# A last matrix product in three token passes over resident weights, with the final norm one pass behind

## The chip, the cores and the metric

One core of a Trainium2 chip runs one decoder layer. The metric is the device time of one execution in microseconds (us). TensorE multiplies, VectorE and ScalarE move and scale, GpSimd helps, SyncE (SP) issues the DMA transfers between HBM and the on-chip memory SBUF. Products land in PSUM, eight banks of 512 fp32 columns on 128 partitions.

## The reference

All arithmetic is fp32. There are 1024 prompt tokens and 8 sample tokens, 1032 rows `x` of width 1024. The layer mixes tokens, attends over a memory, and ends so:

```python
        a, bgate = jnp.split(rmsnorm(x, g_ffn[l]) @ w_ffn_in[l], 2, axis=-1)
        x = x + (jax.nn.silu(a) * bgate) @ w_ffn_out[l]
    return rmsnorm(x, g_final), jnp.stack(new_h), jnp.stack(new_p)
```

where `rmsnorm(x, g)` is `x * rsqrt(mean(x*x) + 1e-6) * g` over the width. `w_ffn_out` is 2816 x 1024. The rows of the result go out as `y_prompt` and `y_sample`; the states and the memory's keys and values are further outputs.

## The kernel before

Activations lie with the width on the partitions: 8 blocks of 128 channels by 1032 tokens, cut into three chunks of 344 tokens (`CH`). An fp32 product is made of three single-pass products: every operand is rounded into a `hi` part and a rest `lo`, and a block of a chunk takes hi x hi, hi x lo and lo x hi (L1472 to L1474).

The kernel runs through phases, each a product whose weights come in stripes of 128 output channels. A stripe goes through the same steps in every phase. SP loads it into one of two buffers `raw` (`load_stripe`, L409). ScalarE rounds it into `w_hi` (`split_hi`, L714) when TensorE has let go of that buffer. VectorE subtracts, `w_lo = raw - w_hi` (`split_lo`, L1020). TensorE then multiplies the stripe with chunk 0, 1 and 2 into PSUM banks 0, 1 and 2. The engines run their own programs and meet only through semaphores: `mm_done` counts finished chunks, `evac` chunks read out of PSUM, `hi_made` and `lo_made` split stripes.

The feed-forward part takes the hidden width in three groups of 8, 8 and 6 blocks. `in16` makes the last six blocks of hidden activations, `s_hi` and `s_lo`. The last phase, `down16`, multiplies them with the last 768 rows of `w_ffn_out`: 8 stripes, 3 chunks each, 18 matmuls a chunk. VectorE adds each chunk to `acc`, the sum over all groups with the residual (`ffn_down`, L1428), and subtracts for the next stripe after the first chunk of the present one (L1436), two chunks ahead of its use. GpSimd squares each chunk and sums it into `sqfin` (`final_squares`, L622 and L625).

When the last chunk is in `acc`, the end follows (L1454 to L1462 on VectorE, L1803 to L1823 on TensorE, L998 to L1007 on ScalarE, L513 to L519 on SP). TensorE transposes blocks of 128 tokens into PSUM, eight 128 x 128 transposes a block (`turn_y`, L1810), and sums the squares over the channels with 18 matmuls of one column (L1819). ScalarE makes the factors `fac` by Ln and Exp (L1001, L1006). VectorE multiplies each of the nine token blocks by factor and gain into one of three buffers `ytok` (L1461), and SP stores it (L517). A buffer is used again when its store has landed.

Of the kernel before, what the change touches and what calls it, by code (L numbers as in the profile page):

```python
# [34 lines left out]
P = 128  # L35
# [3 lines left out]
NS = 8  # L39
# [20 lines left out]
Y_BANKS = (3, 5, 0)  # L60
# [24 lines left out]
def hybrid_layer(nc, t):  # L85
# [7 lines left out]
    with ExitStack() as ctx:  # L93
# [130 lines left out]
        gfin = put("gfin", [P, D], at=r3 + Z + 2 * CH * 4)  # L224
        ytok = [put(f"ytok{n}", [P, D], at=r0 + 4096 * n) for n in range(3)]
# [12 lines left out]
        raw_in = [sem(f"raw_in{s}") for s in range(2)]  # L238
        gain_on = sem("gain_on")
# [8 lines left out]
        x_in = [sem(f"x_in{n}") for n in range(9)]  # L248
# [44 lines left out]
        new_out = [sem(f"new_out{s}") for s in range(4)]  # L293
# [67 lines left out]
        y_turned = sem("y_turned")  # L361
        yfac = sem("yfac")
# [4 lines left out]
        y_out = [sem(f"y_out{s}") for s in range(3)]  # L367
# [33 lines left out]
        def _(sp):  # L401
# [30 lines left out]
            for p in phases:  # L432
# [60 lines left out]
                if p is phases[-1]:  # L493
                    sp.dma_start(gfin[:, :], t["g_final"].unsqueeze(0).to_broadcast([P, D])).then_inc(gfin_in, 16)
# [18 lines left out]
            for n in range(9):  # L513
                rows = P if n < 8 else NS
                sp.wait_ge(y_made, n + 1)
                dst = t["y_prompt"][0, n * P:(n + 1) * P, :] if n < 8 else t["y_sample"].rearrange("b o d -> (b o) d")
                sp.dma_start(dst, ytok[n % 3][0:rows, :]).then_inc(y_out[n % 3], 16)  # L517
            for n in range(3):
                sp.wait_ge(y_out[n], 16 * 3)  # L519
            for n in range(4):  # L520
                sp.wait_ge(new_out[n], 16 * 2)
# [24 lines left out]
        def _(pool):  # L546
# [63 lines left out]
            def final_squares():  # L610

                pool.wait_ge(s_made, 3 * FB)
                pool.memset(sqfin[:, :], 0.0).then_inc(fsq_added, 1)

                def body(i, last):
                    for s in range(2):
                        for c in range(NC):
                            e = 6 * i + 3 * s + c
                            a = acc[:, bass.ds(2 * i + s, 1), c * CH:(c + 1) * CH].squeeze(1)
                            pool.wait_ge(evac, p.done + e + 1)  # L620
                            pool.wait_ge(fsq_added, e + 1)
                            pool.tensor_tensor(fp[:, c % 2, :], a, a, ALU.mult).then_inc(fsq_made, 1)  # L622
                            pool.wait_ge(fsq_made, e + 1)
                            cc = sqfin[:, c * CH:(c + 1) * CH]
                            pool.tensor_tensor(cc, cc, fp[:, c % 2, :], ALU.add).then_inc(fsq_added, 1)  # L625
                pairs(pool, p, body)
# [79 lines left out]
        def _(act):  # L706
# [259 lines left out]

            for p in phases[2:]:
# [30 lines left out]
            act.preload_act_table_set(LN_EXP)  # L998
            act.wait_ge(fsum, 1)
            for rows, cols in ((P, slice(0, 8)), (NS, slice(8, 9))):  # L1000
                last = act.activation(fac[0:rows, cols], bank[7][0:rows, cols], ACT.Ln, scale=1.0 / D,  # L1001
                                      bias=eps[0:rows, 0:1])
            last.then_inc(yfac, 1)
            act.wait_ge(yfac, 1)
            for rows, cols in ((P, slice(0, 8)), (NS, slice(8, 9))):
                last = act.activation(fac[0:rows, cols], fac[0:rows, cols], ACT.Exp, scale=-0.5)  # L1006
            last.then_inc(yfac, 1)  # L1007
# [3 lines left out]
        def _(dve):  # L1011
# [426 lines left out]

            for p in phases[2:]:
# [10 lines left out]
                elif p.name.startswith("in"):  # L1450
                    ffn_in(p)
                else:
                    ffn_down(p)
            dve.wait_ge(gfin_in, 16)  # L1454
            dve.wait_ge(yfac, 2)
            for n in range(9):
                rows = P if n < 8 else NS
                dve.wait_ge(y_turned, n + 1)
                if n >= 3:
                    dve.wait_ge(y_out[n % 3], 16 * (n // 3))  # L1460
                dve.scalar_tensor_tensor(ytok[n % 3][0:rows, :], wide(Y_BANKS[n % 3])[0:rows, :],  # L1461
                                         fac[0:rows, n:n + 1], gfin[0:rows, :], ALU.mult, ALU.mult).then_inc(y_made, 1)  # L1462
# [3 lines left out]
        def _(pe):  # L1466
# [308 lines left out]

            for p in phases[2:]:
# [19 lines left out]
                elif p.name.startswith("in"):  # L1796
                    product(p, x_hi, x_lo, norm_sums(2) if p.name == "in0" else None)
                else:
# [3 lines left out]

            pe.wait_ge(evac, phases[-1].done + 8 * NC)  # L1803

            def turn_y(n):
                rows = P if n < 8 else NS
                if n >= 3:
                    pe.wait_ge(y_made, n - 2)
                for k in range(KB):
                    last = pe.transpose(wide(Y_BANKS[n % 3])[0:rows, k * P:(k + 1) * P],  # L1810
                                        acc[:, k, n * P:n * P + rows], ident[:, :])
                last.then_inc(y_turned, 1)

            turn_y(0)
            turn_y(1)
            pe.wait_ge(fsq_added, 8 * NC + 1)
            for n in range(9):
                rows = P if n < 8 else NS
                last = pe.matmul(bank[7][0:rows, n:n + 1], sqfin[:, n * P:n * P + rows], ones[:, 0:1],  # L1819
                                 start=True, stop=True)  # L1820
            last.then_inc(fsum, 1)
            for n in range(2, 9):
                turn_y(n)  # L1823
# [27 lines left out]
```

## Time and profile before

| | us |
|---|---|
| median of 3 runs | 1575.87 (1574.88 to 1577.63) |
| span of the profiled execution | 1574.0 |
| `down16` on TensorE, first to last matmul's start | 1486.06 to 1553.85 |
| from the last matmul's start to the end of the span | 20.2 |

The page gives the span from the first to the last instruction of one profiled execution and no other time of that execution; the runs' times are taken around it. The profile names engines PE (TensorE), DVE (VectorE), ACT (ScalarE), POOL (GpSimd), SP; a trailing q is an engine's own instruction queue, PEld a weight load. The busy time of a matmul in the profile includes its latency, so two that follow one another overlap: the distance between starts is what one costs in a stream.

### The profile page before, as it was taken

The numbers are of one execution on the slowest core, as the hardware profiler recorded it, in microseconds if no ns is written. First come the engines' busy times: TensorE is split into PE (matmuls) and PEld (weight loads), VectorE is DVE, ScalarE is ACT, GpSimd is POOL, SyncE is SP. The second block draws the span as 40 slices with busy tenths as digits, with TensorE's granted clock in tenths as the row PEclk, the third lists the DMA queues.
The fourth block names the chain that finished last, engine by engine and source line by source line (L and its number), as shares of the span: only waits on it lengthen the run. The fifth ranks groups of instructions, "written<-read, shape, count | busy, mean of one in ns | idle before, by whom it ended". The sixth has DMA issues, their size and how long they took to land.

```text
span 1574.0 us, 25337 instructions
## 1 busy us (share of the span) xinstructions
PE 1531.5 (97%) x9837; PEld 1481.7 (94%) x9837; DVE 753.2 (48%) x1294; ACT 322.8 (21%) x474; POOL 365.7 (23%) x325
## 2 busy tenths in 40 slices
PE   7999999979999998999999999999999999999998
PEld 7999999949999997769999999999999999999997
DVE  5222656587753255446764544433445322344434
ACT  4023333371021122321121111101111110111110
POOL 2110211154541053004541110001111000111163
PEclk8999999999999999999999999999999999999999
DMA  5111100321121276331111111111111111111112
GB/s 162 45 49 41 40 27 27 83 77 41 41 80 40 81 247 206 102 98 38 43 43 51 48 45 40 54 40 54 40 53 40 54 41 54 40 48 59 41 40 107
DMA packets 154993, 100.84 MB, mean 64 GB/s; under 512 B 9502, under 2 KB 147742, under 8 KB 154941
## 3 DMA queue, kind: packets, MB, share of 16 engines
q1 hardware_dynamic: 154949, 100.24, 21.0%
q8 instruction: 29, 0.48, 0.1%
q14 instruction: 15, 0.12, 0.0%
HBM read 91.50 MB, written 8.96 MB: 64 GB/s over the span
## 4 chain that ended last, share of the span: by engine, by line
PE 83%; DVE 2%; issue 2%; POOL 1%; ACT 1%; DMA 1%; POOLq 0%; DVEq 0%; ACTq 0%
PE pm L1472 24%; PE pm L1474 24%; PE pm L1473 24%; PE pm L1734 2%; PE pm L1745 2%; PE pm L1716 2%; POOL w_lo L638 1%; PE pm L1541 1%; PE pm L1553 1%; PE pm L1579 0%; PE pm L1555 0%; PE pm L1538 0%; PE pm L1724 0%; DVE ytok L1461 0%; PE pm L1598 0%
## 5 line engine op out<-in xcount | busy, mean ns | idle before, releaser
L1472 PE MATMUL pm<-x_hi,w_hi 128*128 128x344 f32 x1728 | 556.1, 322 | 0.2 <-DVE proj L1054 0.2
L1473 PE MATMUL pm<-x_lo,w_hi 128*128 128x344 f32 x1728 | 552.1, 320 | 0.0
L1474 PE MATMUL pm<-x_hi,w_lo 128*128 128x344 f32 x1728 | 552.1, 320 | 0.0
L1472 PEld LDWEIGHTS pm<-x_hi,w_hi 128*128 128x128 f32 x1728 | 324.9, 188 | 1.7 <-issue 0.5
L1473 PEld LDWEIGHTS pm<-x_lo,w_hi 128*128 128x128 f32 x1728 | 324.9, 188 | 0.2
L1474 PEld LDWEIGHTS pm<-x_hi,w_lo 128*128 128x128 f32 x1728 | 325.0, 188 | 0.0
L714 ACT ACTIVATE w_hi<-raw 128x1024 fp32r<-128x1024 f32 x128 | 135.7, 1060 | 879.2 <-PE pm L1474 765.6
L575 POOL TENSOR_TENSOR raw<-raw,gains 128x1024 f32<-128x1024 f32 x72 | 138.0, 1918 | 718.0 <-DMA raw<-in_w_ffn_in 563.6
L1472 PE MATMUL pm<-s_hi,w_hi 128*128 128x344 f32 x528 | 168.9, 320 | 0.0
L1474 PE MATMUL pm<-s_hi,w_lo 128*128 128x344 f32 x528 | 168.7, 320 | 0.0
L1473 PE MATMUL pm<-s_lo,w_hi 128*128 128x344 f32 x528 | 168.5, 319 | 0.0
L1020 DVE TENSOR_TENSOR w_lo<-raw,w_hi 128x1024 fp32r<-128x1024 f32 x112 | 148.3, 1324 | 7.9 <-ACT w_hi L714 7.9
L1474 PEld LDWEIGHTS pm<-s_hi,w_lo 128*128 128x128 f32 x528 | 99.2, 188 | 0.0
L1473 PEld LDWEIGHTS pm<-s_lo,w_hi 128*128 128x128 f32 x528 | 99.2, 188 | 0.0
L1472 PEld LDWEIGHTS pm<-s_hi,w_hi 128*128 128x128 f32 x528 | 99.2, 188 | 0.0
L1054 DVE TENSOR_TENSOR fa<-pm,rb 128x344 f32<-128x344 f32 x66 | 34.0, 516 | 135.8 <-PE pm L1474 132.4
L1054 DVE TENSOR_TENSOR fp<-pm,rb 128x344 f32<-128x344 f32 x66 | 34.1, 516 | 114.6 <-PE pm L1474 114.6
L1054 DVE TENSOR_TENSOR proj<-pm,rb 128x344 f32 (+1 forms) x60 | 30.7, 514 | 116.1 <-PE pm L1474 116.1
L1428 DVE TENSOR_TENSOR acc<-pm,acc 128x344 f32 (+1 forms) x48 | 24.8, 516 | 113.8 <-PE pm L1474 113.8
L1472 PE MATMUL pm<-y_hi,w_hi 128*128 128x344 f32 x192 | 61.5, 320 | 0.7 <-issue 0.7
L1472 PE MATMUL pm<-o_hi,w_hi 128*128 128x344 f32 x192 | 61.6, 321 | 0.0
L1474 PE MATMUL pm<-o_hi,w_lo 128*128 128x344 f32 x192 | 61.4, 320 | 0.0
(246 smaller groups left out, 1983.4 us busy)
## 6 DMA issues: line engine op xcount, KB each, us to landing
raw<-in_w_ffn_in SPq DMA_DIRECT2D x44, 512.0 KB, 3.8
raw<-in_w_in SPq DMA_DIRECT2D x20, 512.0 KB, 3.8
raw<-in_w_mem_kv SPq DMA_DIRECT2D x16, 512.0 KB, 4.4
kc<-in_cache_mem_k SPq DMA_DIRECT2D x16, 512.0 KB, 4.7
vc<-in_cache_mem_v SPq DMA_DIRECT2D x16, 512.0 KB, 4.0
raw<-in_w_ffn_out SPq DMA_DIRECT2D x16, 512.0 KB, 3.6
xt<-in_x_prompt SPq DMA_DIRECT2D x8, 512.0 KB, 6.1
raw<-in_w_out SPq DMA_DIRECT2D x8, 512.0 KB, 3.5
```

What stands on the lines that cost most here:

```text
L575: pool.tensor_tensor(raw[:, s, :, :], raw[:, s, :, :], g, ALU.mult).then_inc(gain_on, 1)
L638: pool.tensor_tensor(w_lo[n[2]][:, :, :], raw[:, n[2], :, :], w_hi[n[2]][:, :, :].bitcast(F32), ALU.subtract).then_inc(lo_made, 1)
L714: act.activation(w_hi[s][:, :, :], raw[:, s, :, :], ACT.Copy).then_inc(hi_made, 1)
L1020: dve.tensor_tensor(w_lo[s][:, :, :], raw[:, s, :, :], w_hi[s][:, :, :].bitcast(F32), ALU.subtract).then_inc(lo_made, 1)
L1054: dve.tensor_tensor(dst, bank[c][:, 0:CH], rb[:, c * CH:(c + 1) * CH], ALU.mult).then_inc(evac, 1)
L1428: dve.tensor_tensor(a, bank[c][:, 0:CH], add, ALU.add).then_inc(evac, 1)
L1472: pe.matmul(out, w_hi[s][:, k, :], hi[:, k, x0:x0 + cols], start=(k == 0), stop=False)
L1473: pe.matmul(out, w_hi[s][:, k, :], lo[:, k, x0:x0 + cols], start=False, stop=False)
L1474: last = pe.matmul(out, w_lo[s][:, k, :], hi[:, k, x0:x0 + cols], start=False, stop=(k == kb - 1))
L1716: last = pe.matmul(wide(0)[:, h * XD:(h + 1) * XD], qs[:, 2 * h + d, :], kvT[:, 2 * h + d, :], start=(d == 0), stop=(d == 1))
L1734: last = pe.matmul(wide(4)[:, (2 * h + d) * P:(2 * h + d + 1) * P], vnat[:, a, h * XD + d * P:h * XD + (d + 1) * P], prT[:, 2 * h + a, :], ...
L1745: last = pe.matmul(bank[6 + d][0:NS * H, :], spz[:, s, :], vc[s][:, d * 512:(d + 1) * 512], start=False, stop=stop and s == 1)
```

## The change

The last phase gets code of its own on every engine. The loop order of `down16` turns round: TensorE runs through all eight stripes for tokens 0 to 343, then for the next 344, then for the rest, in three passes of eight chunks. The split weights of all stripes stay: stripes 0 and 1 in the old buffers, 2 to 7 in new ones over memory that `in16` read last (`x_hi`, `x_lo`), so that their splits wait for its end. Two further raw buffers take stripes 4 and 5. Chunk e goes to bank e % 3.

ScalarE multiplies every finished chunk by the final gain, now a value per partition, into `yt`; the gain is loaded as 128 x 8 values instead of 128 copies of the row. One pass later TensorE sums the squares of that third (`square_rows`) after the pass's second chunk and transposes its three token blocks of 128, 128 and 88 rows (`turn_y`) after the fourth to sixth; ScalarE makes the third's factors, VectorE scales a block after the fifth to seventh chunk, and SP stores it. After the last pass come only the last third's transposes, sums, factors, three blocks (two scaled by VectorE, one by ScalarE) and their stores. The square of the very last chunk is made by ScalarE. There are four `ytok` buffers, and the loops of the phase are unrolled.

The diff, cut to its core:

```diff
-Y_BANKS = (3, 5, 0)
+Y_BANKS = (3, 5)
+TAIL = ((0, P), (P, P), (2 * P, CH - 2 * P))
...
+        wf_hi, wf_lo = ([put(f"wf_{x}{j}", [P, fb_last, P], F32R, at=f0_ + (6 * n + j - 2) * fb_last * P * 4)
+                         for j in range(2, 8)] for n, x in enumerate(("hi", "lo")))
+        f0_ += 12 * fb_last * P * 4
+        rawx = [put(f"rawx{n}", [P, fb_last, P], at=f0_ + n * fb_last * P * 4) for n in range(2)]
+        f0_ += 2 * fb_last * P * 4
+        yt = [put(f"yt{n}", [P, KB, CH], at=f0_ + n * KB * CH * 4) for n in range(2)]
...
+                    load_stripe(p, 0, 0)
+                    load_stripe(p, 0, 1)
+                    for j in range(2, 8):
+                        if j in (4, 5):
+                            sp.wait_ge(mm_done, p.done)
+                        else:
+                            sp.wait_ge(lo_made, p.first + {2: 1, 3: 2, 6: 3, 7: 4}[j])
+                        v, off, step, extra = stripe_src(p, 0, 0)
+                        sp.dma_start(fraw[j], v[:, :, j * P:(j + 1) * P]).then_inc(
+                            rawx_in[j - 4] if j in (4, 5) else raw_in[j % 2], 16)
+                    continue
...
+            for q in range(9):
+                c, (off, rows) = q // 3, TAIL[q % 3]
+                tok = c * CH + off
+                if q == 7:
+                    sp.wait_ge(yt_made, 8 * NC + 1)
+                else:
+                    sp.wait_ge(y_made, min(q, 7) + 1)
+                if q < 8:
+                    sp.dma_start(t["y_prompt"][0, tok:tok + rows, :], ytok[q % 4][0:rows, :]).then_inc(y_out[q % 4], 16)
+                else:
+                    sp.dma_start(t["y_prompt"][0, tok:TP, :], ytok[0][0:TP - tok, :]).then_inc(y_out[0], 16)
+                    sp.dma_start(t["y_sample"].rearrange("b o d -> (b o) d"),
+                                 ytok[0][TP - tok:rows, :]).then_inc(y_out[1], 16)
...
+                for c in range(NC):
+                    cc = sqfin[:, c * CH:(c + 1) * CH]
+                    for j in range(8 if c < NC - 1 else 7):
+                        pool.wait_ge(evac, p.done + 8 * c + j + 1)
+                        pool.wait_ge(fsq_added, n + 1)
+                        a = acc[:, j, c * CH:(c + 1) * CH]
+                        pool.tensor_tensor(fp[:, n % 2, :], a, a, ALU.mult).then_inc(fsq_made, 1)
+                        n += 1
+                        pool.wait_ge(fsq_made, n)
+                        pool.tensor_tensor(cc, cc, fp[:, (n - 1) % 2, :], ALU.add).then_inc(fsq_added, 1)
...
+            def last_hi(j):
+                p = phases[-1]
+                if j in (4, 5):
+                    act.wait_ge(rawx_in[j - 4], 16)
+                else:
+                    act.wait_ge(raw_in[j % 2], p.first * 8 + {2: 32, 3: 32, 6: 48, 7: 48}[j])
+                act.wait_ge(mm_done, p.done)
+                act.activation(fw_hi[j][:, :, :], fraw[j], ACT.Copy).then_inc(hi_made, 1)
+
+            def factors_(c):
+                act.wait_ge(fsum, c + 1)
+                both = ((P, slice(3 * c, 3 * c + 2)), (TAIL[2][1], slice(3 * c + 2, 3 * c + 3)))
+                for rows, cols in both:
+                    last = act.activation(fac[0:rows, cols], bank[7][0:rows, cols], ACT.Ln, scale=1.0 / D,
+                                          bias=eps[0:rows, 0:1])
+                last.then_inc(yfac, 1)
...
+                elif p is phases[-1]:
+                    act.wait_ge(gfin_in, 16)
+                    act.preload_act_table_set(LN_EXP)
+                    for e in range(8 * NC):
+                        c, j = divmod(e, 8)
+                        if e + 1 < 8:
+                            if e == 0:
+                                split_next(p, 0, 0, False)
+                            else:
+                                last_hi(e + 1)
+
+                        act.wait_ge(evac, p.done + e + 1)
+                        a = acc[:, j, c * CH:(c + 1) * CH]
+                        if e == 8 * NC - 1:
+                            act.activation(sqlast[:, :], a, ACT.Square).then_inc(sqlast_made, 1)
+                        if c == 2 and j == 0:
+                            act.wait_ge(y_turned, 3)
+                        act.activation(yt[c % 2][:, j, :], a, ACT.Copy, scale=gfin[:, j:j + 1]).then_inc(yt_made, 1)
+                        if c and j == 3:
+                            factors_(c - 1)
+                    factors_(2)
+                    rows = TAIL[1][1]
+                    act.wait_ge(y_turned, 8)
+                    act.wait_ge(yfac, 6)
+                    act.wait_ge(y_out[3], NEW_STORES + 16)
+                    act.activation(ytok[3][0:rows, :], wide(5)[0:rows, :], ACT.Copy, scale=fac[0:rows, 7:8]).then_inc(yt_made, 1)
...
+            def last_rows(q):
+                rows = TAIL[q % 3][1]
+                dve.wait_ge(y_turned, q + 1)
+                dve.wait_ge(yfac, 2 * (q // 3) + 2)
+                if q >= 4:
+                    dve.wait_ge(y_out[q % 4], NEW_STORES + 16 * (q // 4))
+                bank_ = 0 if q == 8 else Y_BANKS[q % 2]
+                dve.tensor_scalar(ytok[q % 4][0:rows, :], wide(bank_)[0:rows, :], fac[0:rows, q:q + 1], None,
+                                  ALU.mult).then_inc(y_made, 1)
+
+            def last_down(p):
+                dve.wait_ge(acc_made, 8 * NC)
+                dve.wait_ge(evac, p.done)
+                for e in range(8 * NC):
+                    c, j = divmod(e, 8)
+                    a = acc[:, j, c * CH:(c + 1) * CH]
+                    dve.wait_ge(mm_done, p.done + e + 1)
+                    dve.tensor_tensor(a, bank[e % 3][:, 0:CH], a, ALU.add).then_inc(evac, 1)
+                    if e + 1 < 8:
+                        if e == 0:
+                            split_lo((p, 0, 1))
+                        else:
+                            dve.wait_ge(hi_made, p.first + e + 2)
+                            dve.tensor_tensor(fw_lo[e + 1][:, :, :], fraw[e + 1],
+                                              fw_hi[e + 1][:, :, :].bitcast(F32), ALU.subtract).then_inc(lo_made, 1)
+                    if c and j >= 4 and j < 7:
+                        last_rows(3 * (c - 1) + j - 4)
+                last_rows(6)
+                last_rows(8)
...
+            def turn_y(q, ks):
+                c, (off, rows) = q // 3, TAIL[q % 3]
+                out = wide(0 if q == 8 else Y_BANKS[q % 2])
+                for k in ks:
+                    pe.wait_ge(yt_made, 8 * c + k + 1)
+                    last = pe.transpose(out[0:rows, k * P:(k + 1) * P], yt[c % 2][:, k, off:off + rows], ident[:, :])
+                if ks[-1] == KB - 1:
+                    last.then_inc(y_turned, 1)
+
+            def square_rows(c):
+                pe.wait_ge(fsq_added, 8 * c + (9 if c < NC - 1 else 8))
+                if c:
+                    pe.wait_ge(yfac, 2 * c)
+                if c == NC - 1:
+                    pe.wait_ge(sqlast_made, 1)
+                for q in range(3 * c, 3 * c + 3):
+                    off, rows = TAIL[q % 3]
+                    last = pe.matmul(bank[7][0:rows, q:q + 1], sqfin[:, c * CH + off:c * CH + off + rows], ones[:, 0:1],
+                                     start=True, stop=(c < NC - 1))
+                    if c == NC - 1:
+                        last = pe.matmul(bank[7][0:rows, q:q + 1], sqlast[:, off:off + rows], ones[:, 0:1],
+                                         start=False, stop=True)
+                last.then_inc(fsum, 1)
+
+            def last_product(p):
+                pe.wait_ge(evac, p.done)
+                for e in range(8 * NC):
+                    c, j = divmod(e, 8)
+                    if c == 0:
+                        pe.wait_ge(lo_made, p.first + j + 1)
+                    if e >= 3:
+                        pe.wait_ge(evac, p.done + e - 2)
+                    for k in range(fb_last):
+                        cols = slice(c * CH, (c + 1) * CH)
+                        out = bank[e % 3][:, 0:CH]
+                        pe.matmul(out, fw_hi[j][:, k, :], s_hi[:, k, cols], start=(k == 0), stop=False)
+                        pe.matmul(out, fw_hi[j][:, k, :], s_lo[:, k, cols], start=False, stop=False)
+                        last = pe.matmul(out, fw_lo[j][:, k, :], s_hi[:, k, cols], start=False, stop=(k == fb_last - 1))
+                    last.then_inc(mm_done, 1)
+                    if c and j == 1:
+                        square_rows(c - 1)
+                    if c and 3 <= j <= 5:
+                        q = 3 * (c - 1) + j - 3
+                        if q >= 2:
+                            pe.wait_ge(y_made, q - 1)
+                        turn_y(q, range(KB))
+                pe.wait_ge(y_made, 5)
+                turn_y(6, range(KB - 1))
+                pe.wait_ge(y_made, 6)
+                turn_y(7, range(KB - 1))
+                pe.wait_ge(evac, p.done + 8 * NC - 1)
+                turn_y(8, range(KB - 1))
+                square_rows(NC - 1)
+                for q in range(6, 9):
+                    turn_y(q, [KB - 1])
```

## Rows read from the trace of the kernel before

**Rows 1.** The page's head: the span.

```profile
span 1574.0 us, 25337 instructions
```

**Rows 2.** Groups by line, last product: busy us, mean ns | idle before.

```profile
L1473 PE MATMUL pm<-s_lo,w_hi 128*128 128x344 f32 x138 | 44.1, 319 | 0.0
```

**Rows 3.** Timeline of PE: start us, us, instruction [idle before <- releaser].

```profile
1486.06 0.32 PE L1472 MATMUL pm<-s_hi,w_hi 128*128 128x344 f32 x1
...
1551.17 0.32 PE L1472 MATMUL pm<-s_hi,w_hi 128*128 128x344 f32 x1
...
1553.85 0.32 PE L1474 MATMUL pm<-s_hi,w_lo 128*128 128x344 f32 x1
1554.78 1.96 PE L1810 MATMUL pm<-ident,acc 128*128 128x128 f32 x16 [0.61 <-DVE acc L1428]
1556.61 2.07 PE L1819 MATMUL pm<-ones,sqfin 128*128 128x1 f32 x18
```

**Rows 4.** The chain that ended last: start us, us, what.

```profile
1554.21 0.53 DVE acc L1428
...
1556.74 1.95 PE pm L1819 x18
...
1558.72 0.41 ACT fac L1001 x2
...
1559.54 1.29 DVE ytok L1461
...
1560.85 2.70 DMA out_y_prompt<-ytok
```

**Rows 5.** Timeline of DVE at the start of the last product.

```profile
1486.26 0.52 DVE L1054 TENSOR_TENSOR fp<-pm,rb 128x344 f32<-128x344 f32 x1 [1.79 <-PE pm L1474]
...
1489.22 0.52 DVE L1428 TENSOR_TENSOR acc<-pm,acc 128x344 f32 x1 [0.96 <-PE pm L1474]
1489.65 1.22 DVE L1020 TENSOR_TENSOR w_lo<-raw,w_hi 128x1024 fp32r<-128x1024 f32 x1
```

**Rows 6.** Timeline of ACT there.

```profile
1486.26 1.06 ACT L714 ACTIVATE w_hi<-raw 128x1024 fp32r<-128x1024 f32 x1 [9.83 <-PE pm L1474]
```

**Rows 7.** The tile raw from 1490: time from issue to landing of its loads.

```profile
DMA to landing us min/median/max: 3.0/3.1/3.2
```

**Rows 8.** Timeline of SP, its loads for the last product.

```profile
1447.10 0.41 SPq L494 DMA_DIRECT2D gfin<-in_g_final  x1
1459.68 65.70 SPq L409 DMA_DIRECT2D raw<-in_w_ffn_out  x8
```

**Rows 9.** By source line, a like form elsewhere: ns min/median/max, first and last start.

```profile
L1357 DVE TENSOR_SCALAR o_hi<-pm x8: 1223/1224/1226, 635.2 to 713.2; 128x1024 f32 x7, 128x1024 fp32r<-128x1024 f32 x1
```

**Rows 10.** Timeline of POOL, the last chunk's square and sum.

```profile
1554.80 0.76 POOL L622 TENSOR_TENSOR fp<-acc 128x344 f32<-128x344 f32 x1 [1.06 <-DVE acc L1428]
1555.64 0.91 POOL L625 TENSOR_TENSOR sqfin<-sqfin,fp 128x344 f32<-128x344 f32 x1
```

**Rows 11.** Windows: busy us of five engines, granted clock, DMA share, GB/s.

```profile
1561.50:1562.00 0.50, 0.50 (x5) 0.50 (x3) 0.50 (x2) 0.00 (x0) 0.00 (x0) 0.50 0.62 246
1562.00:1562.50 0.50, 0.50 (x4) 0.50 (x4) 0.50 (x2) 0.00 (x0) 0.00 (x0) 0.50 0.99 401
...
1572.50:1573.00 0.50, 0.00 (x0) 0.00 (x0) 0.00 (x0) 0.00 (x0) 0.00 (x0) 0.50 0.53 82
```

**Rows 12.** Windows earlier: granted clock 1.00 is 2.4 GHz, 0.50 1.2.

```profile
164.00:168.00 4.00, 1.49 (x10) 1.21 (x8) 3.87 (x5) 1.13 (x3) 1.03 (x1) 0.98 0.00 0
168.00:170.00 2.00, 1.73 (x9) 1.73 (x9) 1.65 (x4) 2.00 (x4) 0.00 (x0) 0.50 0.00 0
...
346.00:358.00 12.00, 6.64 (x22) 3.28 (x21) 12.00 (x18) 10.59 (x18) 0.00 (x0) 1.00 0.00 0
```

**Rows 13.** Timeline of PE at the low clock.

```profile
170.33 0.49 PE L1473 MATMUL pm<-x_lo,w_hi 128*128 128x344 f32 x1
170.61 0.49 PE L1474 MATMUL pm<-x_hi,w_lo 128*128 128x344 f32 x1
```

More of the change, by code:

```diff
@@ L223, in hybrid_layer @@
         sqfin = put("sqfin", [P, T], at=r3)
-        gfin = put("gfin", [P, D], at=r3 + Z + 2 * CH * 4)
-        ytok = [put(f"ytok{n}", [P, D], at=r0 + 4096 * n) for n in range(3)]
+        gfin = put("gfin", [P, KB], at=r3 + Z + 2 * CH * 4)
+        sqlast = put("sqlast", [P, CH], at=r3 + Z + 2 * CH * 4 + 32)
+        y_at = (r0 + 6 * Z, r0 + 6 * Z + 4096, r0 + 14 * Z, r0 + 14 * Z + 4096)
+        ytok = [put(f"ytok{n}", [P, D], at=at) for n, at in enumerate(y_at)]
+        fb_last = GROUPS[-1][1]
+        f0_ = base
+        wf_hi, wf_lo = ([put(f"wf_{x}{j}", [P, fb_last, P], F32R, at=f0_ + (6 * n + j - 2) * fb_last * P * 4)
[4 more added lines that the diff above has]
+        yt = [put(f"yt{n}", [P, KB, CH], at=f0_ + n * KB * CH * 4) for n in range(2)]
+        assert f0_ + 2 * KB * CH * 4 <= base + 16 * Z
+        fw_hi, fw_lo = w_hi + wf_hi, w_lo + wf_lo
+        fraw = [raw[:, 0, 0:fb_last, :], raw[:, 1, 0:fb_last, :], raw[:, 0, 0:fb_last, :], raw[:, 1, 0:fb_last, :],
+                rawx[0][:, :, :], rawx[1][:, :, :], raw[:, 0, 0:fb_last, :], raw[:, 1, 0:fb_last, :]]
         xt = [put(f"xt{n}", [P, D], at=r0 + n * 4096) for n in range(9)]
@@ L238, in hybrid_layer @@
         raw_in = [sem(f"raw_in{s}") for s in range(2)]
+        rawx_in = [sem(f"rawx_in{n}") for n in range(2)]
         gain_on = sem("gain_on")
@@ L247, in hybrid_layer @@
         chain = sem("chain")
-        x_in = [sem(f"x_in{n}") for n in range(9)]
+        load_in = [sem(f"load_in{n}") for n in range(9)]
+        x_in, X_LOADS = load_in, 16
         x_turned = sem("x_turned")
@@ L292, in hybrid_layer @@
         new_read = sem("new_read")
-        new_out = [sem(f"new_out{s}") for s in range(4)]
+        out_done = [sem(f"out_done{s}") for s in range(4)]
+        new_out, y_out, NEW_STORES = out_done, out_done, 32
         o_all = sem("o_all")
@@ L361, in hybrid_layer @@
         y_turned = sem("y_turned")
+        yt_made = sem("yt_made")
+        sqlast_made = sem("sqlast_made")
         yfac = sem("yfac")
@@ L512, in _ @@
                             load_values(n, s)
[L513 to L519, printed above, removed]
+            for q in range(9):
[11 more added lines that the diff above has]
+                                 ytok[0][TP - tok:rows, :]).then_inc(y_out[1], 16)
             for n in range(4):
-                sp.wait_ge(new_out[n], 16 * 2)
+                sp.wait_ge(y_out[n], NEW_STORES + (48, 48, 32, 32)[n])
             sp.wait_ge(kn_out, 16)
@@ L613, in final_squares @@
                 pool.memset(sqfin[:, :], 0.0).then_inc(fsq_added, 1)
[L615 to L626, printed above, removed]
+                n = 0
+                for c in range(NC):
[8 more added lines that the diff above has]
+                        pool.tensor_tensor(cc, cc, fp[:, (n - 1) % 2, :], ALU.add).then_inc(fsq_added, 1)
             def split_kv():
@@ L965, in sample_softmax @@
                                bias=sst[:, 1:2], accum_out=sst[:, 2:3]).then_inc(sex, 1)
+            def last_hi(j):
[13 more added lines that the diff above has]
+                last.then_inc(yfac, 1)
+                act.wait_ge(yfac, 2 * c + 1)
+                for rows, cols in both:
+                    last = act.activation(fac[0:rows, cols], fac[0:rows, cols], ACT.Exp, scale=-0.5)
+                last.then_inc(yfac, 1)
             for p in phases[2:]:
@@ L994, in _ @@
                     pairs(act, p, body, peel=p.name == "in0")
+                elif p is phases[-1]:
[23 more added lines that the diff above has]
+                    act.activation(ytok[3][0:rows, :], wide(5)[0:rows, :], ACT.Copy, scale=fac[0:rows, 7:8]).then_inc(yt_made, 1)
                 else:
                     split_only(p)
[L998 to L1007, printed above, removed]
         @block.vector
@@ L1451, in _ @@
                     ffn_in(p)
+                elif p is phases[-1]:
+                    last_down(p)
                 else:
                     ffn_down(p)
[L1454 to L1462, printed above, removed]
         @block.tensor
@@ L1797, in _ @@
                     product(p, x_hi, x_lo, norm_sums(2) if p.name == "in0" else None)
+                elif p is phases[-1]:
+                    last_product(p)
                 else:
@@ L1801, in _ @@
                     product(p, s_hi, s_lo, lambda c: pe.wait_ge(s_made, 3 * (f0 + fb) - 2 + c), fb)
[L1803 to L1823, printed above, removed]
 INS = ["x_prompt", "x_sample", "mem_prompt", "state_hgrn", "state_pool", "cache_mem_k", "cache_mem_v", "g_mix",
```

4 lines of the change are left out of this document (2 added, 2 removed).

## The prediction

> **What bounds the kernel now.** I read the page's head first, a span of 1574.0 us [rows 1], then the groups of the last product: with 18 matmuls a chunk, TensorE's rows of that stretch have no idle time at all, as the one shown [rows 2]. So that product is bound by TensorE alone; the weight split that feeds it (ScalarE's rounding, VectorE's subtraction) lies beside it. The timeline of TensorE gives the pitch: the last chunk's first matmul starts at 1551.17 and its 18th at 1553.85, 2.68 / 17 = 0.157 us each, so a chunk is 2.83 us and the 24 chunks are 68 us [rows 3]. Then I read the chain that ended last. One pitch after the last matmul's start TensorE is free, at 1554.01, and the span ends at 1574.0: a tail of 20.0 us in which the sums, the factors, nine scaled token blocks and their stores follow one another, with VectorE and the stores carrying most of it [rows 4]. The change goes for this tail. What it must not disturb is the row with zero idle time.
>
> **The new pass order, stripe by stripe.** Before, a weight stripe serves three chunks, 8.5 us, and its successor is split meanwhile. After the change the first pass uses each stripe for one chunk, 2.83 us, so all eight stripes must be ready within 23 us. The order written for VectorE in the first pass is: wait for chunk e, evacuate it, then subtract for stripe e+1. TensorE's chunk e+1 waits for that subtraction. The two engines therefore alternate; the order of the program leaves nothing to hide the subtraction behind. One stall, from the rows: the evacuation starts 0.36 after the last matmul's start (1553.85 to 1554.21) [rows 3, 4]; the subtraction starts 0.43 after the evacuation (1489.22 to 1489.65) and takes 1.22 on 1024 columns [rows 5]; TensorE starts 0.04 after VectorE's end (1554.74 to 1554.78) [rows 3, 4], and I add 0.05 for its restart: 16 transposes took 1.83 there, 0.10 more than 16 at the 0.108 of the sums that follow, of which I take half [rows 3, 4]. Less the 0.157 that would have passed anyway: 0.36 + 0.43 + 1.22 + 0.04 + 0.05 - 0.16 = 1.94 us for stripe 1, which is still split over all 1024 columns. Stripes 2 to 7 have 768. That form is not in the trace. On this engine 344 columns take 0.52 and 1024 take 1.22 [rows 5], so a straight line gives 0.95; the stall is 1.67, and six are 10.0. The ends for the unknown form are 0.52 and 1.22 each, so 7.4 to 11.6 for the six.
>
> The product's start moves too. It used to begin at 1486.06, while VectorE had not read the preceding product's last chunk (1486.26 to 1486.78) [rows 3, 5]. Now it waits for every evacuation of that product: start at 1486.82 plus the restart, 0.8 us late. First pass: 0.8 + 1.95 + 10.0 = **12.8 us** of new TensorE idle time.
>
> What else could be late there? ScalarE rounds stripe e+1 after the copy of chunk e-1, one whole chunk ahead of VectorE, and takes 1.06 [rows 6]; stripe 1's rounding runs from 1486.26, three microseconds before it is needed. Loads land 3.1 after their issue [rows 7]. On SP, stripe 3 waits for stripe 1's subtraction, and stripes 4 and 5 queue behind that wait though their own buffers are free; yet stripe 3's own subtraction comes nearly two periods of 2.83 + 1.67 later, and 6 and 7 have more than that. The gain's load, now scattered, keeps its place, issued at 1447.10, 12 us ahead of the next load at 1459.68 [rows 8], and its reader, ScalarE, is not free before 1476 (idle 9.83 ahead of 1486.26) [rows 6]. I cost these at nothing; with the cover gone a late load would cost up to 3 us.
>
> **What moves into the product.** In passes two and three TensorE also turns the third behind it: 2 x 24 transposes. Sixteen take 1554.78 to 1556.61, 0.114 each [rows 3], so 5.5 us; the six small sums at 1.95 / 18 = 0.108 [rows 4] are 0.65. **6.1 us** that TensorE, the bound, must now do inside the product; in the old tail most of it ran beside VectorE and the stores. A wait stands in front of each transpose, but those are satisfied. No row shows such a train with waits; I take the plain 0.114, and as the upper end the 0.157 of a matmul of the product, 7.5 us instead of 5.5; a gain is excluded, since TensorE does these one after another. The other engines have room. VectorE does one evacuation (0.52) and one row block (1.22, the same form from the same memory [rows 9]) in a chunk of 2.83 or more, so TensorE's wait for the chunk three back is met. GpSimd's square and sum take 0.76 + 0.91 [rows 10], two chunks ahead of the sums that read them.
>
> **The new tail**, from TensorE free (old 1554.01): 21 transposes 2.4, six small sums 0.65. The last chunk's square and copy on ScalarE are done 0.72 + 2 x 1.06 = 2.85 after at the most [rows 4, 6], so they stay hidden. Sums to factors take 0.03 (1558.69 to 1558.72), factors to the first row block 0.82 (1558.72 to 1559.54) [rows 4], the row block 1.22 [rows 9]: the first store is issued at +5.2, where the old one came 1560.85 - 1554.01 = 6.8 after. ScalarE makes a second block meanwhile, which by its other work on 1024 columns takes about 1.06 [rows 6], and VectorE the third, ready at +6.4. Data of the old first store began to flow about 0.85 after its issue, and 512 KB took 1.3 us at 401 GB/s [rows 4, 11]. So 344 tokens of 4 KB, 1.41 MB, flow from +6.0 to +9.5. The old data ended some 1.4 us before the span did (82 GB/s over the half microsecond to 1573.0, a fifth of the full rate) [rows 11], so the new tail ends at **+10.9** against 20.0: **9.1 us** saved. Ends: 8 to 10, by whether the three stores flow without a break.
>
> Sum: 12.8 + 6.1 - 9.1 = **+9.8 us**. The profiled execution's span is 1574.0; the median of the runs shown, 1575.87, is 1.9 above it, which lies outside the span and stays. Forecast 1575.87 + 9.8 = **1585.7 us**, 0.6% slower.
>
> **Rivals.** (a) The clock falls in the first pass. It was granted at 1.2 GHz right after a stretch where TensorE was busy 1.49 of 4 us, but it stayed at 2.4 GHz over 346 to 358, with 6.64 of 12, that is 55% [rows 12]. The first pass is busy 2.83 of 4.5, 63%, nearer to the second row. At 1.2 GHz the pitch is 0.28 (170.33 to 170.61) [rows 13], 0.13 more for each of 144 matmuls: 18 us for the whole pass, some 9 if it swings. That gives 1595. The Trainium skill's "TensorE: Matmul & The Clock Gate", section "A second HAM failure mode: psum-queue depth-cycling", speaks for this rival: it says that frequent small pauses between groups of matmuls, each waiting on a PSUM buffer, made the clock swing between its two levels. By that rule the time would be the 1595; no stretch of this trace has this very rhythm.
>
> (b) On the other side: the stall isn't exposed, because the subtraction for the next stripe ends while the chunk before it still runs. Then 0.8 + 6.1 - 9.1 = -2.2, 1573.7 us. It decides at a stall of (9.1 - 6.1 - 0.8) / 7 = 0.3 us a stripe; below that the kernel isn't slower. For it speaks only that the copies of all eight stripes have memory of their own; against it, that VectorE's queue puts the evacuation first, and that evacuation alone lasts 0.52.
>
> (c) The change doesn't do what it says: the thirds don't follow behind, because a row block on VectorE delays the evacuations or TensorE waits for a copy, so that the tail stays long. If half of the saving were lost, +14.4, 1590. Against it: 0.52 + 1.22 in 2.83.
>
> **How the numbers follow.** Forecast 0.80, (a) 0.11, (b) 0.04, (c) 0.05. Low end: the six subtractions at 0.52 (-2.6), the tail at its best (-0.9), a fast set of runs (-0.6): 1581.6. High end: subtractions at 1.22 (+1.6), slow transposes (+2.0), a slow set of runs (+0.4): 1589.7. A difference under 0.2% (3.2 us) is about what a measurement of this kernel can't tell from no change. The forecast, (a) and (c) are all beyond it; (b) at 1573.7 lies within it, and a little of it beyond on the fast side. Faster 0.02, same 0.03, slower 0.95.
>
> **What would show it.** In the changed profile's first pass, seven waits of TensorE for VectorE's subtraction, 1.7 to 1.9 us each, about 12 in sum, where there were none; the last matmul of the product some 19 us later; transposes at 0.11 inside passes two and three; a tail of about 11 us after the last matmul. I am wrong if those waits are under half a microsecond, if the granted clock falls below full between the product's start and its ninth chunk, or if TensorE waits in passes two and three.

## The result, and the profile after

The changed kernel takes 1589.53 us in the median of four runs (1588.43 to 1591.88), the kernel before 1576.75 beside it (four runs): the ratio is 1.0088, 95% interval 1.0075 to 1.0101. The change makes the kernel slower, as forecast, but by 12.8 us and not by 9.8; scaled to the median shown before, 1575.87, it stands at 1589.74, just beyond the upper end of the stated range, 1589.7.

Executions differ by some microseconds in stages that the change leaves alone: over nine further profiles the last matmul of `in16` starts 1.4 us earlier to 5.5 us later than before. So traces are compared here from that matmul on. Two lengths carry the story: **the product**, from there to the start of the last matmul of `down16`, and **the tail**, from one pitch (0.157) later to the end of the span.

| | product | tail | sum, less that of before |
|---|---|---|---|
| before | 67.95 | 20.03 | |
| changed, first profile (`after`) | 89.37 | 11.72 | +13.1 |
| changed, second profile (`after_again`) | 87.88 | 11.72 | +11.6 |

The tail gave back 8.3 us. The product lost 20 to 21.4. The waits of the changed kernel, from 1488 on, name the loss (who waited <- for whom, line, us in total, times, longest; the rows of TensorE, PE, and of its weight loads, PEld, answer to the idle time of 0.0 in [rows 2]):

```profile
PEld pm L1906 <- DVE wf_lo L1534: 10.6, 6, 1.8
PE pm L1906 <- DVE wf_lo L1534: 8.8, 6, 1.5
...
PEld pm L1906 <- DVE w_lo L1092: 2.1, 1, 2.1
...
PE pm L1906 <- DVE w_lo L1092: 1.8, 1, 1.8
...
PEld pm L1906 <- DVE fp L1126: 0.9, 1, 0.9
PE pm L1906 <- DVE fp L1126: 0.6, 1, 0.6
```

Seven waits for VectorE's subtraction (`w_lo` once, `wf_lo` six times), one for the evacuation at the start, and none in passes two and three. The timeline of TensorE shows three of these eight gaps; they are read from start to start, since a matmul's busy time overlaps the next one's.

```profile
1488.88 0.32 PE L1569 MATMUL pm<-x_hi,w_lo 128*128 128x344 f32 x1
1489.81 0.43 PE L1906 MATMUL pm<-s_hi,w_hi 128*128 128x344 f32 x1 [0.61 <-DVE fp L1126]
...
1492.59 0.32 PE L1908 MATMUL pm<-s_hi,w_lo 128*128 128x344 f32 x1
1494.75 0.43 PE L1906 MATMUL pm<-s_hi,w_hi 128*128 128x344 f32 x1 [1.84 <-DVE w_lo L1092]
...
1495.92 0.49 PE L1906 MATMUL pm<-s_hi,w_hi 128*128 128x344 f32 x1
1496.21 0.49 PE L1907 MATMUL pm<-s_lo,w_hi 128*128 128x344 f32 x1
...
1503.64 0.32 PE L1908 MATMUL pm<-s_hi,wf_lo 128*128 128x344 f32 x1
1505.44 0.43 PE L1906 MATMUL pm<-s_hi,wf_hi 128*128 128x344 f32 x1 [1.47 <-DVE wf_lo L1534]
```

The gap at the start is 0.93, that of stripe 1 is 2.16, those of stripes 2 to 7 are 1.80 each. The rows at 1495.92 and 1496.21 lie 0.29 apart: there the clock was low, as its windows show (busy us of PE, PEld, DVE, ACT and POOL, then the granted clock, DMA share, GB/s):

```profile
1489.80:1495.60 5.80, 3.95 (x23) 3.67 (x24) 3.01 (x5) 1.88 (x3) 2.84 (x3) 1.00 0.01 1
1495.60:1499.00 3.40, 3.40 (x14) 3.40 (x13) 0.00 (x0) 0.00 (x0) 0.71 (x1) 0.50 0.96 272
1499.00:1526.00 27.00, 18.17 (x106) 16.44 (x106) 8.29 (x12) 7.18 (x11) 13.98 (x12) 1.00 0.14 40
1526.50:1578.40 51.90, 51.90 (x351) 51.75 (x350) 15.41 (x22) 10.58 (x24) 27.02 (x32) 1.00 0.13 49
```

One stretch of 3.4 us in the first pass ran at 1.2 GHz; the other six gaps left the clock at 2.4, and passes two and three are busy without a break. In the second profile of the same kernel the clock stayed full all through the first pass; that is the 1.49 us between the two products in the table.

VectorE's timeline in the first pass shows the order that makes a gap: evacuation, then subtraction, then a wait for the next chunk ([rows 5] is the old order's start).

```profile
1504.00 0.52 DVE L1528 TENSOR_TENSOR acc<-pm,acc 128x344 f32<-128x344 f32 x1 [3.19 <-PE pm L1908]
1504.43 0.95 DVE L1534 TENSOR_TENSOR wf_lo<-raw,wf_hi 128x768 fp32r<-128x768 f32 x1
1508.58 0.52 DVE L1528 TENSOR_TENSOR acc<-pm,acc 128x344 f32<-128x344 f32 x1 [3.20 <-PE pm L1908]
```

The subtraction at 1504.43 follows its evacuation without a wait, so the rounded stripe was there in time. Further down, the distance of evacuations gives the price of what moved into the product, against 2.83 for a plain chunk: 3.42 where three sums stand between, 3.71 where a block is turned.

```profile
1532.54 0.52 DVE L1528 TENSOR_TENSOR acc<-pm,acc 128x344 f32<-128x344 f32 x1 [2.31 <-PE pm L1908]
1535.96 0.52 DVE L1528 TENSOR_TENSOR acc<-pm,acc 128x344 f32<-128x344 f32 x1 [2.91 <-PE pm L1908]
1538.78 0.52 DVE L1528 TENSOR_TENSOR acc<-pm,acc 128x344 f32<-128x344 f32 x1 [2.30 <-PE pm L1908]
1542.49 0.52 DVE L1528 TENSOR_TENSOR acc<-pm,acc 128x344 f32<-128x344 f32 x1 [3.19 <-PE pm L1908]
```

And the tail, which answers to [rows 4]: 21 transposes, then the sums, then the last three transposes on TensorE; the factors let VectorE start at 1582.83; SP issues the stores.

```profile
1578.41 2.45 PE L1876 MATMUL pm<-ident,yt 128*128 128x128 f32 x21
1580.70 0.28 PE L1888 MATMUL pm<-ones,sqfin 128*128 128x1 f32 x2
1580.84 0.36 PE L1891 MATMUL pm<-ones,sqlast 128*128 128x1 f32 x2
...
1581.82 0.52 PE L1876 MATMUL pm<-ident,yt 128*128 128x128 f32 x3
```

```profile
1582.83 2.47 DVE L1518 TENSOR_SCALAR ytok<-pm,fac 128x1024 f32<-128x1024 f32 x2 [3.71 <-ACT fac L1021]
```

```profile
1584.14 0.81 SPq L552 DMA_DIRECT2D out_y_prompt<-ytok  x2
1585.33 0.45 SPq L554 DMA_DIRECT2D out_y_prompt<-ytok  x1
1585.82 1.12 SPq L555 DMA_DIRECT2D out_y_sample<-ytok  x1
```

### The profile page after: what moved, and what is told of

Same layout as the page of the kernel before. It is cut to its first block and busy times, and to the rows that moved or that the text cites. A ratio compares the mean times of both kernels' runs of the same rounds, so it can differ in the third digit from the quotient of the medians.

```text
span 1590.1 us, 25224 instructions
## 1 busy us (share of the span) xinstructions
PE 1534.4 (96%) x9843; PEld 1483.6 (93%) x9843; DVE 754.2 (47%) x1293; ACT 337.9 (21%) x508; POOL 364.8 (23%) x323
## 5 line engine op out<-in xcount | busy, mean ns | idle before, releaser
L750 ACT ACTIVATE w_hi<-raw 128x1024 fp32r<-128x1024 f32 x122 | 129.5, 1062 | 830.9 <-PE pm L1569 698.1
L1092 DVE TENSOR_TENSOR w_lo<-raw,w_hi 128x1024 fp32r<-128x1024 f32 x106 | 142.3, 1342 | 7.9 <-ACT w_hi L750 7.9
L1567 PE MATMUL pm<-s_hi,w_hi 128*128 128x344 f32 x384 | 122.9, 320 | 0.0
L1569 PE MATMUL pm<-s_hi,w_lo 128*128 128x344 f32 x384 | 122.7, 319 | 0.0
L1568 PE MATMUL pm<-s_lo,w_hi 128*128 128x344 f32 x384 | 122.6, 319 | 0.0
L1568 PEld LDWEIGHTS pm<-s_lo,w_hi 128*128 128x128 f32 x384 | 72.2, 188 | 0.0
L1567 PEld LDWEIGHTS pm<-s_hi,w_hi 128*128 128x128 f32 x384 | 72.2, 188 | 0.0
L1569 PEld LDWEIGHTS pm<-s_hi,w_lo 128*128 128x128 f32 x384 | 72.1, 188 | 0.0
L1569 PE MATMUL pm<-y_hi,w_lo 128*128 128x344 f32 x192 | 61.4, 320 | 0.0
```

The lines of the kernel that those rows point to most:

```text
L750: act.activation(w_hi[s][:, :, :], raw[:, s, :, :], ACT.Copy).then_inc(hi_made, 1)
L1092: dve.tensor_tensor(w_lo[s][:, :, :], raw[:, s, :, :], w_hi[s][:, :, :].bitcast(F32), ALU.subtract).then_inc(lo_made, 1)
L1567: pe.matmul(out, w_hi[s][:, k, :], hi[:, k, x0:x0 + cols], start=(k == 0), stop=False)
L1568: pe.matmul(out, w_hi[s][:, k, :], lo[:, k, x0:x0 + cols], start=False, stop=False)
L1569: last = pe.matmul(out, w_lo[s][:, k, :], hi[:, k, x0:x0 + cols], start=False, stop=(k == kb - 1))
```

## Experiments: the first pass

Theory A is that of the prediction: in the first pass TensorE and VectorE take turns, by the order of VectorE's program. Rival B says that the stripes arrive late for another reason, their loads or ScalarE's rounding. Rival C is the clock. `e2_start`, `e4_filled`, `e5_lo_only` and `after_again` are one execution each; they are read by product and tail, not by their times.

**Both orders turned round** (`e1_swap`). VectorE subtracts for the next stripe before it evacuates, and ScalarE rounds one stripe further ahead.

```diff
 (ScalarE)
+                    split_next(p, 0, 0, False)
                     for e in range(8 * NC):
-                        if e + 1 < 8:
-                            if e == 0:
-                                split_next(p, 0, 0, False)
-                            else:
-                                last_hi(e + 1)
+                        if e + 2 < 8:
+                            last_hi(e + 2)
 (VectorE)
-                    dve.wait_ge(mm_done, p.done + e + 1)
-                    dve.tensor_tensor(a, bank[e % 3][:, 0:CH], a, ALU.add).then_inc(evac, 1)
                     if e + 1 < 8:
...
+                    dve.wait_ge(mm_done, p.done + e + 1)
+                    dve.tensor_tensor(a, bank[e % 3][:, 0:CH], a, ALU.add).then_inc(evac, 1)
```

Expected:

> Two edits of order, no work added or removed: in the first pass VectorE subtracts for stripe e+1 before it evacuates chunk e, and ScalarE rounds a stripe one chunk earlier. Theory A (the alternation of TensorE and VectorE is the loss): the seven gaps of 1.8 to 2.2 us go, and with them the refills and the low clock behind them, 12 to 15 us; the time falls from some 1589.5 to 1575 to 1578, level with the kernel before; the start's wait of 0.8 and the 6.5 us of transposes and sums stay. Rival B (the stripes simply arrive too late, by their loads or their rounding on ScalarE): gaps of over 1 us stay at stripes 3 to 7, and the time stays above 1583.

Measured: 1575.41 us against 1576.39 of before, ratio 0.9993 (0.9984 to 1.0003). In the waits of its first pass TensorE has one row left, that of the start:

```profile
PEld pm L1904 <- DVE fp L1124: 0.9, 1, 0.9
PE pm L1904 <- DVE fp L1124: 0.6, 1, 0.6
```

The product is 75.24 long, 12.6 less than the changed kernel's at full clock, and the tail 11.73. The same loads are early enough once the order lets them be, so B is out for the loads. For the roundings this run alone doesn't say it, since it moves them forward too; the next one does. With no work removed, two changes of order take the whole loss back.

**VectorE's order alone** (`e5_lo_only`), ScalarE's left as it was:

> The changed kernel with VectorE's order alone turned round in the first pass (subtract for stripe e+1, then evacuate chunk e); ScalarE's order stays. Theory A: the gaps shrink from 1.8 to what ScalarE's chain still needs, since it rounds stripe e+1 only after the copy of chunk e-1: evacuation 0.52, copy 0.58, rounding 0.83, subtraction 0.95 against a chunk of 2.83, so 0.2 to 0.4 us are left at each of stripes 2 to 7, some 9 us of the first pass's loss go. Rival B (ScalarE's rounding is what TensorE waits for): gaps stay over 1 us.

The product is 77.72: 10.2 of the 12.6 us come from VectorE's order by itself. TensorE's longest wait in the first pass for a weight is 0.7, so B is out for the roundings as well:

```profile
PEld pm L1906 <- DVE wf_lo L1532: 2.5, 6, 0.7
```

VectorE now waits for the rounding, which follows ScalarE's copy (timelines of VectorE and of ScalarE):

```profile
1500.48 1.28 DVE L1532 TENSOR_TENSOR wf_lo<-raw,wf_hi 128x768 fp32r<-128x768 f32 x1 [1.39 <-ACT wf_hi L1010]
1501.88 0.52 DVE L1535 TENSOR_TENSOR acc<-pm,acc 128x344 f32<-128x344 f32 x1
1503.79 1.27 DVE L1532 TENSOR_TENSOR wf_lo<-rawx,wf_hi 128x768 fp32r<-128x768 f32 x1 [1.39 <-ACT wf_hi L1010]
1504.98 0.50 DVE L1535 TENSOR_TENSOR acc<-pm,acc 128x344 f32<-128x344 f32 x1
...
1508.28 0.52 DVE L1535 TENSOR_TENSOR acc<-pm,acc 128x344 f32<-128x344 f32 x1
```

```profile
1502.43 0.58 ACT L1069 ACTIVATE yt<-acc,gfin 128x344 f32<-128x344 f32 x1 [1.99 <-DVE acc L1535]
1502.92 0.83 ACT L1010 ACTIVATE wf_hi<-rawx 128x768 fp32r<-128x768 f32 x1
```

A chunk lasts 3.2 on average here (evacuations from 1501.88 to 1508.28, two chunks), 0.37 over the 2.83. That this lies within the expected 0.2 to 0.4 is partly luck: the four expected pieces add up to 2.88, only 0.05 over a chunk, but the subtraction took 1.27 to 1.28 here and not 0.95. With 0.95 the two chunks' 6.40 would be an estimated 5.75, against 5.66 for two full chunks. So most of what is left comes with the longer subtraction (the last section says what it collides with).

**The start** (`e2_start`): TensorE waits for the bank that it writes, not for all three.

```diff
-                pe.wait_ge(evac, p.done)
...
-                    if e >= 3:
-                        pe.wait_ge(evac, p.done + e - 2)
+                    pe.wait_ge(evac, p.done + e - 2)
```

> One wait changed: TensorE starts the last product when bank 0 alone is read out, as the kernel before did, instead of waiting for all three banks. Theory A: the gap of 0.9 us between the two products goes and nothing else, so 0.8 us less; the seven gaps of 1.8 to 2.2 stay. It is also a second look at the clock in the first pass: if the fall seen in the changed kernel comes with the gap at stripe 1, it may show here again; if it hung on the gap at the start and that at stripe 1 together, it doesn't.

The product is 86.94, 0.94 less than in the changed kernel's profile at full clock: 0.78 is the gap, and the first chunk, which no gap precedes now, takes 2.68 from its first to its last matmul's start instead of 2.79. The seven gaps stand as they were, and the clock stayed full.

**The gaps filled** (`e4_filled`): nine matmuls of no use in each.

```diff
+                    if e < 7:
+                        for k in range(9):
+                            pe.matmul(bank[7][:, 0:CH], fw_hi[j][:, k % fb_last, :], s_hi[:, k % fb_last, 0:CH],
+                                      start=True, stop=True)
```

> Adds nine matmuls of 344 columns into an unused bank after each of the first seven chunks of the first pass, 9 x 0.157 = 1.4 us, inside gaps of 1.8. Theory A (the gaps are set by VectorE, and TensorE's fill costs nothing): evacuations come at the same distance of 4.57 us. If the clock's fall at the start of the first pass is caused by these gaps, it isn't seen here, and stripe 1's chunk takes 2.8 us and not 4.3. If the fall is independent of them, it can be seen here too.

Evacuations come 4.57 apart, as without the fill, and the product is 87.85:

```profile
1498.79 0.52 DVE L1528 TENSOR_TENSOR acc<-pm,acc 128x344 f32<-128x344 f32 x1 [3.19 <-PE pm L1908]
...
1503.36 0.52 DVE L1528 TENSOR_TENSOR acc<-pm,acc 128x344 f32<-128x344 f32 x1 [3.19 <-PE pm L1908]
```

So 63 matmuls more cost nothing, because VectorE sets the period. The clock stayed full.

**The same kernel again** (`after_again`), for the clock:

> The changed kernel as it is, once more. If the clock's fall in the first pass comes with the gap at the start and that at stripe 1, 2.16, in one stretch, it shows again within the first two chunks and costs 1.6 us; if it was chance, it is absent or elsewhere.

It didn't fall: the product is 87.88, and its window, beside that of `e3_few_turns` (below), which has the same first pass, reads

```profile
1491.20:1498.90 7.70, 5.84 (x35) 5.55 (x36) 3.02 (x5) 1.88 (x3) 3.56 (x3) 1.00 0.21 62
```

```profile
1491.50:1494.90 3.40, 3.40 (x13) 3.03 (x11) 0.00 (x0) 0.00 (x0) 0.43 (x1) 0.50 1.08 296
```

Four profiles have the unfilled gap of 2.16 at stripe 1. In two of them the clock fell behind it for 3.4 us; in none did it fall behind one of the six gaps of 1.80; with the gaps filled it did not fall. Rival C is a matter of 1.5 us in some executions, not of 9. Which executions it meets stays open. Three of the four profiles have the gap at the start too, and the two with the low clock are among them; four profiles don't tell chance from cause, and filling the gaps was tried once.

## Experiments: what moved, and the tail

**Few transposes in the passes** (`e3_few_turns`): seven of the eight transposes of six token blocks are left out.

```diff
-                        turn_y(q, range(KB))
+                        turn_y(q, [KB - 1])
```

> Leaves out seven of the eight transposes of each of the six token blocks that are turned in passes two and three (42 of 48), so that those blocks of the output hold old PSUM contents; all else as in the changed kernel. Theory A (what moves into the product is paid in full, since TensorE never waits there): 42 x 0.109 = 4.6 us less than the changed kernel, about 1585. Rival: they lie in TensorE time that something else would leave idle anyway, then under 1 us less.

1584.52 us, ratio to before 1.0053 (1.0036 to 1.0070). Its product, with the low clock in it, is 84.77 against 89.37 in the changed profile that also had it: 4.60 us for 42 transposes, 0.1095 each. What moves into the product is paid to the full.

**Three repairs together** (`e6_three`): the two order edits, the start, and in the tail the last third's sums ahead of 13 of its 24 transposes instead of 3.

```diff
                 pe.wait_ge(y_made, 6)
-                turn_y(7, range(KB - 1))
-                pe.wait_ge(evac, p.done + 8 * NC - 1)
-                turn_y(8, range(KB - 1))
+                turn_y(7, range(4))
                 square_rows(NC - 1)
-                for q in range(6, 9):
-                    turn_y(q, [KB - 1])
+                turn_y(6, [KB - 1])
+                turn_y(7, range(4, KB))
+                turn_y(8, range(KB))
```

> The changed kernel with the two order edits of the first pass, TensorE's start after bank 0 alone, and the last third's sums put ahead of most of its transposes. Theory A: level with the kernel before from the order edits, 0.8 to 0.9 less from the start, and the tail shorter by 11 transposes at 0.109, 1.1 to 1.2 us: 1573.2 to 1574.2, ratio 0.998 to 0.9987. Rival: the stores' data set the tail's end whatever the factors do; then the tail keeps its 11.7 and the ratio is 0.9988 or more.

1573.82 against 1576.06, ratio 0.9981 (0.9971 to 0.9992): a little below the kernel before, by an interval that leaves out 1, though by no more than the 0.2% that the prediction called hard to tell from nothing. The product is 75.01 long, the tail 10.90, 0.8 shorter where 1.1 to 1.2 was expected. The first row block starts 3.38 behind the last evacuation's start instead of 4.23, 0.85 less, and the end moves by nearly as much, so the stores don't hold it.

```profile
1562.77 0.52 DVE L1533 TENSOR_TENSOR acc<-pm,acc 128x344 f32<-128x344 f32 x1 [1.13 <-PE pm L1904]
1566.15 2.47 DVE L1516 TENSOR_SCALAR ytok<-pm,fac 128x1024 f32<-128x1024 f32 x2 [2.87 <-ACT fac L1021]
```

Note where it stands: product plus tail are 2.1 us below before. The product itself is still 7.1 longer than the old one, 6.5 for 48 transposes and six sums and 0.6 for a last gap behind the first chunk, since the earlier start meets stripe 1's subtraction; the shorter tail pays 9.1.

**The old order with a better end** (`e7_old_order`): the kernel before with its loops as they were; only the end is rearranged. The sums of the first five blocks need no square of the last chunk, so they can be made when the product ends.

```diff
-            pe.wait_ge(evac, phases[-1].done + 8 * NC)
...
+            pe.wait_ge(fsq_added, 8 * NC)
+            row_sums(0, 5, 7)
+            pe.wait_ge(evac, phases[-1].done + 8 * NC - 1)
             turn_y(0)
             turn_y(1)
             pe.wait_ge(fsq_added, 8 * NC + 1)
-            for n in range(9):
...
+            pe.wait_ge(evac, phases[-1].done + 8 * NC)
+            row_sums(5, 9, 2)
```

ScalarE makes the factors in the same two portions, and VectorE waits for the second one ahead of block 5.

> The kernel before with its old loop order; only the end is rearranged: the sums of squares of the first five token blocks, whose squares are ready when the product ends, come first, their factors next, and the other four follow two blocks of transposes later, into a bank of their own. Theory A (the old tail's loss is the 5.5 us from the product's end to the first scaled block, and it can go without touching the product): the first scaled block starts 3.4 us earlier and the end moves by as much, 1573.0, ratio 0.998. Rival: the stores bind the tail, then under 1.5 us.

1573.49 against 1576.06, ratio 0.9977 (0.9966 to 0.9989). The product is the old 67.95, the tail 16.76, 3.3 shorter. Its chain of work that ended last shows where:

```profile
1556.12 1.01 PE pm L1818 x10
1557.13 0.94 PE pm L1811 x8
...
1558.20 1.29 DVE ytok L1464
...
1559.51 2.71 DMA out_y_prompt<-ytok
```

From the product's end (1555.97) to the first row block are 2.2 us; in the old chain [rows 4] they were 1559.54 - 1554.01 = 5.5. A few lines at the end reach as much as the three passes do with all their repairs.

## Where the prediction held, and which step failed

**The mechanism held.** The alternation of TensorE and VectorE is the loss, at the predicted place and nearly at the predicted size. Stripe 1's gap is 2.16 - 0.16 = 2.00 (forecast 1.94, of which 0.05 for the restart); stripes 2 to 7 have 1.80 - 0.16 = 1.64 (1.67 with the restart); the start 0.77 (0.8 with it). The unknown subtraction on 768 columns took 0.95, on the straight line. No wait of TensorE or VectorE in the first pass is for a load, a rounding or the gain's scattered load, so these cost nothing, as said. Rival (b) is out by the gaps themselves, 1.64 to 2.00 against the 0.3 at which it decides. TensorE waits nowhere in passes two and three, and the tail is 11.7, so rival (c) is out.

**The step that failed** is the price of the small sums, in what moves into the product and again in the new tail. I divided 1.95 us by the 18 of the row in [rows 4] and multiplied by the number of matmuls in the code. But L1819 has nine matmuls, not the 18 that the section on the kernel before gives it, and the profile counts two rows for each; in the changed kernel two rows stand for one matmul, too (the tail's x2 above). A sum is 0.2 us and not 0.108. That is 0.59 a pass in place of 0.32, and 1.1 in the tail in place of 0.65: +1.0 us in all. It is the largest part of the 1.8 by which the sum was too small at full clock (+11.6 and not +9.8). The first store is issued 5.7 behind the product's end (1578.41 to 1584.14) and not 5.2.

The smaller terms that were mis-sized:

- *The restarts.* After each of the eight gaps the chunk itself takes 2.78 from its first to its last matmul's start (1505.44 to 1508.22 in the trace) instead of 2.68 [rows 3]: 0.10 each, where I had taken 0.05. +0.4. The 0.05 rested on the same wrong 0.108.
- *The gaps without the restarts.* Stripe 1's is 0.1 over the forecast, the six others 0.02 each. +0.2.
- *The last stores.* From the first store's issue (1584.14) to the end are 6.0 us, where the forecast has 10.9 - 5.2 = 5.7. +0.3. SP's last issue is 1.12 long; whether that is the reason isn't shown.
- The 48 transposes cost 6 x 0.88 = 5.3, a little under the 5.5.

**The range** was too narrow for another reason as well. Its upper end adds dearer subtractions, dearer transposes and a slow set of runs; the subtractions and the transposes came out as forecast. It leaves out the tail's own lower end, a saving of 8 in place of 9.1, though the working states it; the measured saving is 8.3. With that 1.1 the upper end would have been 1590.8.

**The clock**, rival (a), was given 9 us and a chance of 0.11 as an all-or-nothing case. It came as one stretch of low clock, 1.5 us, in two of four profiles. That a granted clock below full before the ninth chunk would show the prediction wrong stands among its own signs, and in those two profiles the sign is there; the other two signs, waits under half a microsecond in the first pass and waits of TensorE in passes two and three, are not. The section of the Trainium skill that I weighed there ("TensorE: Matmul & The Clock Gate", section "A second HAM failure mode: psum-queue depth-cycling") tells of frequent small pauses between groups of matmuls with which the clock swings. These traces show no swing: one fall behind the longest gap, in two of four profiles, and 2.4 GHz throughout behind the six further gaps of 1.80 in the same pass. The pauses also have another cause here, VectorE's subtraction and not a PSUM bank. A case that can come in part belongs in the range of the forecast, not beside it.

The runs' +12.8 lies between the two profiles' +11.6 and +13.1. How many of the timed executions had the low clock isn't known, so the 1.2 us between +11.6 and +12.8 can't be split between the clock and the scatter of the runs.

## What to carry to other kernels

Turning a loop round so that weights are used once per pass shortens the cover of their preparation by the number of passes: look in the program of the engine that prepares them at what stands ahead of the preparation, and put the preparation ahead of whatever waits for the consumer. Work that leaves a tail for a bound engine's stream is paid there to the full; first see whether the tail's own order can be mended. And when a row is divided by its count, compare that count with the instructions in the code.

## What the hardware showed that was not expected

A subtraction of 128 x 768 on VectorE took 0.95 us in the changed kernel and 1.27 to 1.28 in `e5_lo_only`, all six times in each. What differs is who came first. In the changed kernel it starts ahead of GpSimd's square (1504.43 and 1504.60), which then takes 1.40 instead of the 0.76 of [rows 10]; in `e5_lo_only` it starts at 1500.48, amid GpSimd's running sum:

```profile
1504.60 1.40 POOL L659 TENSOR_TENSOR fp<-acc 128x344 f32<-128x344 f32 x1 [2.16 <-DVE acc L1528]
```

```profile
1500.01 0.93 POOL L662 TENSOR_TENSOR sqfin<-sqfin,fp 128x344 f32<-128x344 f32 x1
```

and the subtraction is the one that is stretched. That rests on the starting times alone; no run took GpSimd's work away. The Trainium skill's "SBUF — State Buffer", section "Who interferes with whom", says that a VectorE instruction with two SBUF inputs contends with a GpSimd instruction that reads SBUF, and that issue order decides who is held up; the traces agree, with 1.28 for 0.95 on the one side and 1.40 for 0.76 on the other.
